# First norm and the convolution's norm turned unscaled, with the row scales applied along tokens; the last two down tiles taken by halves of columns

**Profile.** One profiled execution on the slowest core, in us unless ns is written; L12 is line 12 of the kernel. 1 busy time (PEld: TensorE's weight loads), 2 busy tenths in 40 slices (PEclk: granted clock), 3 DMA queues, 4 the chain that ended last, 5 costly groups with the idle time before them and its releaser, 6 DMA issues.

```text
span 2456.9 us, 45173 instructions
## 1 busy us (share of the span) xinstructions
PE 2359.7 (96%) x15676; PEld 2112.0 (86%) x15676; DVE 1742.9 (71%) x3162; ACT 1350.2 (55%) x2520; POOL 42.0 (2%) x86
## 2 busy tenths in 40 slices
PE   8999999999999999899999999999999989998988
PEld 7889998999988888899999899988888867776866
DVE  4656998999755555675999899856556667765464
ACT  4545555777554545445444677645555536744533
POOL 1000000000000000000000000000000000000010
PEclk9999999999999999999999999999999999999999
DMA  6344555444566666455556444566665642344533
GB/s 227 121 143 151 179 171 163 147 139 144 170 193 195 190 194 191 145 179 173 179 170 174 144 143 143 170 194 190 212 187 176 190 122 83 95 159 138 159 110 120
DMA packets 136825, 397.45 MB, mean 162 GB/s; under 512 B 12304, under 2 KB 13520, under 8 KB 135920
## 3 DMA queue, kind: packets, MB, share of 16 engines
q1 hardware_dynamic: 134144, 384.97, 51.9%
q0 software_dynamic: 2544, 10.67, 1.3%
HBM read 394.54 MB, written 1.05 MB: 161 GB/s over the span
## 4 chain that ended last, share of the span: by engine, by line
PE 69%; DVE 24%; issue 4%; ACT 2%; POOL 0%; DMA 0%; DVEq 0%; ACTq 0%; POOLq 0%; SPq 0%
PE bank L968 28%; PE bank L952 14%; PE bank L838 11%; DVE wl L1582 8%; PE bank L844 7%; PE bank L981 4%; DVE arena L1786 1%; DVE arena L1787 1%; DVE arena L1789 1%; DVE arena L1788 1%; PE bank L905 1%; PE bank L893 1%; ACT wh L1233 1%; PE bank L878 1%; DVE arena L1785 1%
## 5 line engine op out<-in xcount | busy, mean ns | idle before, releaser
L1582 DVE TENSOR_TENSOR wl<-raw,wh 128x1024 fp32r<-128x1024 f32 (+1 forms) x732 | 893.8, 1222 | 516.1 <-ACT wh L1233 502.3
L1233 ACT ACTIVATE wh<-raw 128x1024 fp32r<-128x1024 f32 (+1 forms) x732 | 771.7, 1055 | 643.5 <-PE bank L968 340.1
L952 PE MATMUL bank<-xh,wh 128*128 128x256 f32 x2048 | 512.4, 288 | 0.0
L952 PE MATMUL bank<-xl,wh 128*128 128x256 f32 x2048 | 501.7, 283 | 0.0
L952 PEld LDWEIGHTS bank<-xh,wh 128*128 128x128 f32 x2048 | 392.0, 191 | 1.3 <-issue 0.2
L952 PEld LDWEIGHTS bank<-xl,wh 128*128 128x128 f32 x2048 | 392.8, 192 | 0.0
L952 PE MATMUL bank<-xh,wl 128*128 128x256 f32 x2048 | 293.2, 286 | 13.3 <-DVE wl L1582 13.3
L952 PEld LDWEIGHTS bank<-xh,wl 128*128 128x128 f32 x2048 | 262.8, 191 | 20.8 <-DVE wl L1582 19.2
L968 PE MATMUL bank<-wh,gl 128*128 128x512 f32 x1024 | 274.4, 390 | 1.7 <-DVE gl L1908 1.7
L968 PE MATMUL bank<-wh,gh 128*128 128x512 f32 x1024 | 274.1, 389 | 0.5 <-ACT gh L1391 0.5
L968 PE MATMUL bank<-wl,gh 128*128 128x512 f32 x1024 | 273.8, 389 | 0.0
(11 more groups left out here) (279 smaller groups left out, 2737.5 us busy)
## 6 DMA issues: line engine op xcount, KB each, us to landing
raw<-in_w_upT SPq DMA_DIRECT2D x256, 512.0 KB, 3.6
raw<-in_w_down SPq DMA_DIRECT2D x256, 512.0 KB, 4.3
raw<-in_l_w_in SPq DMA_DIRECT2D x84, 512.0 KB, 3.6
raw<-in_peer_w_query SPq DMA_DIRECT2D x32, 512.0 KB, 3.8
raw<-in_l_w_out SPq DMA_DIRECT2D x28, 512.0 KB, 3.7
raw<-in_attn_w_qkv SPq DMA_DIRECT2D x24, 512.0 KB, 4.3
raw<-in_conv_w_in SPq DMA_DIRECT2D x24, 512.0 KB, 3.8
arena<-in_na_bias POOLq DMA_DIRECT2D x4, 1024.0 KB, 5.9
```

The source lines that it names most:

```text
L952: last = pe.matmul(banks[b][:, 0:SEQ], lhsT=w[part][:, k, :], rhs=x_in[xp][:, k, :], start=(k == 0 and part == 0 and xp == 0), stop=(k == ...
L1233: act.activation(wh[:, n % SPLIT, 0:kts * cols], raw[:, n % RAW, 0:kts * cols], ACT.Copy)\
L1582: tt(wl[:, n % SPLIT, 0:kts * cols], raw[:, n % RAW, 0:kts * cols], wh[:, n % SPLIT, 0:kts * cols].bitcast(F32), ALU.subtract).then_inc(lo ...
```

**Starting point.**

| | before |
|---|---|
| time, median of 3 runs | 2457.4 us (2456.74 to 2458.54) |
| profiled execution: its own time, its span | 2458.76 us, 2456.9 us |
| granted TensorE clock, mean | 0.987 of full speed |
| busy: PE, DVE, ACT, POOL | 2359.7, 1742.9, 1350.2, 42.0 us (96%, 71%, 55%, 2%) |
| PE waits for the diagonal of a norm (L794 on L1609) | 15.8 us in 2 waits, the longest 10.2 us |
| PE waits for `wl` in the plain projections (L952 on L1582) | 13.3 us in 26 waits |
| PE waits for `gl` in the down tiles (L968 on L1908) | 1.7 us in 2 waits |

**Computes.**

```python
def rms_norm(x, gain):                      # rows are tokens, columns are features
    x32 = x.astype(jnp.float32)
    y = x32 * lax.rsqrt(jnp.mean(x32 * x32, axis=-1, keepdims=True) + RMS_EPS)
    return (y * gain.astype(jnp.float32)).astype(x.dtype)

def short_conv_mixer(h, w_in, w_conv, w_out):
    gate_b, gate_c, val = jnp.split(h @ w_in, 3, axis=-1)
    u = gate_c * val
    up = jnp.pad(u, ((0, 0), (1, 1), (0, 0)))
    conv = sum(up[:, j:j + s] * w_conv[j] for j in range(3))
    return (gate_b * conv) @ w_out

# first block, i = 0 (attention) and i = 1 (convolution), 256 tokens x 1024 features
hn = rms_norm(h, norm_mix[i])
h = h + (neighbourhood_attention(hn, ...) if i == 0 else short_conv_mixer(hn, ...))
h = h + peer_mixer(rms_norm(h, norm_ffn[i]), ...)   # 128 up tiles, gelu, 128 down tiles
# second block: an even and an odd layer and a last norm; not touched by the diff
```

**Change tried.** The first norm and the convolution's norm turn the unscaled rows (`turn` in place of `norm`). The squares move behind the splits on ScalarE, and the row scales reach the partitions as rows of tokens (`turn_rows`, a copy to `rows`) after the third weight unit of the projection. There they are multiplied along the tokens into queries and keys, by ScalarE's copy into the values, squared into the convolution's C gate (for C and value together), and once more into the convolution's sum (for the B gate). The last two down tiles of both peer layers do the first 512 columns of both tiles, then the second 512 columns of both; the first half is added to the residual at a semaphore of its own, and in the first layer the first two turns for the convolution follow the last tile but one. In the diff "..." stands for lines left out.

```diff
-SCALES = ("attn", "conv", "mem")
+SCALES = ("mem",)
-WO_TURN, OUT_TURN, EVEN_TURN, ROWS_AFTER = 30, 1, 2, 7
+WO_TURN, OUT_TURN, EVEN_TURN, ROWS_AFTER, ROWS_EARLY = 30, 1, 2, 7, 2
...
+            J.add("rows_attn", n == ROWS_EARLY, ring="other")
...
-        J.add("norm_conv", 4); J.add("conv_in", 12, own=False)
+        J.add("norm_conv", 2, ring="projection"); J.add("conv_in", 2, own=False, ring="projection")
+        J.add("norm_conv", 2, ring="projection"); J.add("rows_conv", ring="other")
+        J.next["projection"] += 2
+        J.add("conv_in", 10, own=False, ring="projection")
         J.add("conv_out", 4, own=False, ring="other"); J.add("norm_peer1", 2, ring="projection")
...
-        x_loaded = sem("x_loaded")
+        x_loaded = [sem(f"x{t}_loaded") for t in range(TT)]
+        half_done = sem("down_first_half_done")
         landed = [sem(f"raw{s}_landed") for s in range(RAW)]
         hi_ready, lo_ready = sem("unit_high_ready"), sem("unit_low_ready")
...
         token = small[:, 60:62]
+        rows, rows_squared = aux_view(6144, SEQ), aux_view(6400, SEQ)
         x_tmp = aux_view(0, 4, 4 * P)
         acts = view(0, N_KEYS, SEQ)
...
             for t in range(TT):
-                sp.dma_start(resid[:, t, :], d["x"][t * P:(t + 1) * P, :]).then_inc(x_loaded, 16)
+                sp.dma_start(resid[:, t, :], d["x"][t * P:(t + 1) * P, :]).then_inc(x_loaded[t], 16)
 
             def load(n):
                 src, kts, cols = units[n]
...
                 for g in groups:
                     j = take(f"norm_{name}", g)
                     t, k0 = g % 2, (g // 2) * 4
-                    pe.wait_ge(residual_ready, 4 * (RES[after] - 1) + g + 1)
+                    if after:
+                        pe.wait_ge(residual_ready, 4 * (RES[after] - 1) + g + 1)
+                    elif g == 0:
+                        pe.wait_ge(norm_loaded, 16 * 2)
+                    if not after:
+                        pe.wait_ge(x_loaded[t], 16)
                     for k in range(4):
                         last = pe.transpose(bank(j)[:, k * P:(k + 1) * P], resid[:, t, (k0 + k) * P:(k0 + k + 1) * P], ident[:])
                     done(last, j)
+
+            def turn_rows(job, name):
+
+                j = take(job, 0)
+                pe.wait_ge(row_scale, ROW_SCALES.index(name) + 1)
+                for t in range(TT):
+                    last = pe.transpose(bank(j)[:, t * P:(t + 1) * P], token[:, t:t + 1].to_broadcast([P, P]), ident[:])
+                done(last, j)
 
             def norm_parts(name):
 
...
                         down(k, i)
-                for t in range(N_KEYS - 4, N_KEYS):
-                    down(t, stop=(t == N_KEYS - 1))
+                for t in range(N_KEYS - 4, N_KEYS - 2):
+                    down(t)
+                pair = (N_KEYS - 2, N_KEYS - 1)
+                for h in range(2):
+                    for t in pair:
+                        g = [x[:, t % SPLIT, :] for x in (gh, gl)]
+                        for part in range(2):
+                            if h == 0:
+                                pe.wait_ge((hi_ready, lo_ready)[part], d0 + t + 1)
+                            w = (wh, wl)[part][:, (d0 + t) % SPLIT, :]
+                            for gp in range(2 - part):
+                                if h == 0 and part == 0:
+                                    pe.wait_ge((g_high, g_low)[gp], N_KEYS * layer + t + 1)
+                                for m in range(TT):
+                                    last = pe.matmul(banks[4 + 2 * m + h][:, :], lhsT=g[gp][:, m * P:(m + 1) * P],
+                                                     rhs=w[:, h * 512:(h + 1) * 512], start=False, stop=part == 1 and t == pair[1])
+                        if h == 1:
+                            last.then_inc(units_used, 1)
+                            if layer == 0 and t == pair[0]:
+                                turn("conv", "peer0", (0, 1))
+                        elif t == pair[1]:
+                            last.then_inc(half_done, 1)
                 unit[0] += 2 * N_KEYS
 
             def even_steps(c, u):
...
                         attention("om", OM, om_heads, head_base["om"], head_step(OM, k))
 
 
-            norm("attn")
+            turn("attn", None, range(4))
 
             def na_unit(n):
 
+                if n == ROWS_EARLY:
+                    turn_rows("rows_attn", "attn")
                 for k in na_steps(n):
                     kind, a = NA[k]
                     if (kind, a) == ("S", 0):
...
 
-            norm("conv")
-            project("conv_in", "TTTTTT", x_in, ready=norm_parts("conv"))
+            for c in range(6):
+
+                def conv_unit(u):
+                    if 4 * c + u == 0:
+                        turn("conv", "peer0", (2, 3))
+                    elif 4 * c + u == ROWS_EARLY:
+                        turn_rows("rows_conv", "conv")
+
+                project("conv_in", "T", x_in, k=2 * c, ready=norm_parts("conv"), after=conv_unit)
             for c in range(2):
                 project("conv_out", "N", conv_out, k=2 * c, ready=lambda k0: split_ready("conv", k0 // 2 + 1),
                         after=lambda u: c == 1 and u == OUT_TURN and turn("peer1", "conv", (0, 1)))
...
 
                 c, t = p // 2, p % 2
-                act.wait_ge(residual_ready, 4 * (RES[after] - 1) + p + 1)
+                if after:
+                    act.wait_ge(residual_ready, 4 * (RES[after] - 1) + p + 1)
+                else:
+                    act.wait_ge(x_loaded[t], 16)
                 act.activation(turn_squares[:, p], resid[:, t, c * 512:(c + 1) * 512], ACT.Square,
                                accum_out=small[:, 2 * t + c:2 * t + c + 1]).then_inc(squared, 1)
 
...
 
-            norm(resid, lambda p: act.wait_ge(x_loaded, 16 * TT), "qkv")
-            norm_split("attn")
+            norm_split("attn", some=(0, 1))
+            highs(first_unit["qkv"])
+            norm_split("attn", some=(2, 3))
+            for p in range(2):
+                squared_part(None, p)
+            highs(first_unit["qkv"] + 1)
+            for p in range(2, 4):
+                squared_part(None, p)
             for n in range(QKV_UNITS + 8):
                 highs(first_unit["qkv"] + n + 1)
                 c = n // 4
-                if n % 4 == 3 and c in (0, 3):
-                    for k in range(2):
-                        i = 4 * (c // 3) + 2 * k
-                        evac(na_q[:, i:i + 2, :].rearrange("p a b -> p (a b)"), J.of("qkv", 2 * c + k), scale=HEAD ** -0.5)
-                elif n % 4 == 3 and c in (2, 5):
+                if n % 4 == 3 and c in (2, 5):
+                    act.wait_ge(row_scale, ROW_SCALES.index("attn") + 1)
                     for t in range(TT):
-                        evac(na_v[:, t, c // 3 * CHUNK:(c // 3 + 1) * CHUNK], J.of("qkv", 2 * c + t))
+                        evac(na_v[:, t, c // 3 * CHUNK:(c // 3 + 1) * CHUNK], J.of("qkv", 2 * c + t), scale=token[:, t:t + 1])
                 attention("na", NA, na_heads, head_base["na"], na_steps(n))
                 split_x("na_oT", na_out, some=[g for g in range(4) if NA_JOINED[g] == n])
                 if n == WO_TURN - 1:
                     turnover("peer0", "wo", first_unit["qkv"] + WO_TURN, first_unit["query0"], x_raw)
                     break
             peer(0)
-            norm(resid, updated("peer0"), "conv_in")
-            norm_split("conv")
+            conv = first_unit["conv_in"]
+            highs(conv - 1)
+            norm_split("conv", some=(0, 1))
+            highs(conv)
+            for p in range(2):
+                squared_part("peer0", p)
+            highs(conv + 1)
+            norm_split("conv", some=(2, 3))
+            for p in range(2, 4):
+                squared_part("peer0", p)
             cT = view(C_C, KT, SEQ)
             for h in range(2):
                 for k in range(2):
...
                     norm_parts("mem", dst=mem_in_T)
                     gated_tiles(MEM_SPLIT, N_KEYS)
                 issued[0] = d0 + N_KEYS
+
+                def add_down(c, t):
+
+                    if c == 0:
+                        dve.wait_ge(half_done, layer + 1)
+                    else:
+                        dve.wait_ge(units_used, d0 + N_KEYS)
+                    r = resid[:, t, c * CHUNK:(c + 1) * CHUNK]
+                    updated(tt(r, banks[4 + 2 * t + c][:, :], r, ALU.add))
+
+                for t in range(TT):
+                    add_down(0, t)
+                if layer == 0:
+                    for g in range(2):
+                        whole("conv", g)
+                    for g in range(2):
+                        lower("conv", g, x_in)
+                lows(d0 + N_KEYS, 1)
+                add_down(1, 0)
                 if layer == 1:
-                    lows(first_unit["mem0"], 1)
-                dve.wait_ge(units_used, d0 + N_KEYS)
-                for c in range(2):
-                    for t in range(TT):
```

(81 more changed lines are left out.)

**After the run.** About level: a run takes 0.26% less time than it did.

| | before | after |
|---|---|---|
| time, median (12 runs each) | 2457.9 us (2454.19 to 2460.1) | 2451.86 us (2447.8 to 2453.03) |
| ratio, 95% interval | | 0.9974 [0.9965, 0.9982], that is 4.4 to 8.6 us less |
| profiled execution: its own time, its span | 2458.76, 2456.9 us | 2447.8, 2445.9 us |
| busy: PE, DVE, ACT | 2359.7, 1742.9, 1350.2 us | 2355.0, 1750.8, 1347.4 us |
| PE waits for the diagonal of a norm | 15.8 us in 2 | none |

The kernel is 6.0 us faster by the medians; forecast were 10.9 us and a range that ends at 2451, 0.9 us under the measured time. The profiled execution after is the fastest of its twelve, so the two spans, 11.0 us apart, overstate the change.

A forecast was written before the change was run, and what follows sets the result against it. The prediction took TensorE, 96% busy, to bound the kernel, so its standing time counts. From 2457.4 us it took 5 for the start and 7 for the convolution, added 1.1 for the second peer layer: 2446.5 us, range 2441.5 to 2451.

The forecast's parts named there:

- The start: First norm turned unscaled: first weight product at about 11.3 us, 6.4 us earlier; 5 us left as an estimate.
- the gains' landing: At the start, the unscaled turn needs only x, the identity and the gains, which land at about 7.4 us.
- given back behind it: Behind the start, the turn of the rows waits perhaps 1 us and costs 0.3 us.
- The convolution's first product: Before the convolution: first weight product allowed at about 995.2 us, 9.5 us earlier; 7 us left after costs.
- VectorE's added products in the convolution: Eight products of about 0.7 us, mostly in VectorE's idle time; together with a wait for the scales 1.2 us.
- a wait for the scales: In the convolution, waiting for the late row scales; counted within 1.2 us, 3 us in the slower case.
- the later turn: At the convolution's norm, turning later costs 1.0 us against the 9.5 us.
- the rows: In the convolution, the rows of tokens' scales cost 0.3 us against the 9.5 us.
- The half columns: Last two down tiles of both peer layers: a new 1.15 us wait for the low gate, nothing back in the second.
- The sum: Whole kernel: 2457.4 - 5 - 7 + 1.1 = 2446.5 us; chance of faster by over 0.2% 0.88.
- The strongest way to slower: Attention swallows the start's gain, added VectorE products, waits and turns lie exposed: 2461.8 us; chance of slower 0.03.

**Why the kernel became faster by less than forecast.**

The main cause of the 6.0 us is that TensorE stands shorter at the two norms that are now turned unscaled. The first weight product starts at 12.36 us instead of 17.70, and the first convolution product 7.07 us after the last low gate of the first peer layer (the last operand that VectorE makes for its down tiles) instead of 16.08. Of these 5.3 and 9.0 us, 7.8 are left at the first memory product (the first product behind the second peer layer): 4.6 from the start, 4.4 from the convolution, less 1.4 at the second peer layer's last tiles. The rest of the kernel is unchanged and adds or takes some us by how long TensorE stays at 1.2 GHz after its stands; the measured interval, 4.4 to 8.6 us, contains the 7.8. Measured a second time, the same two kernels were 8.4 us apart (2447.94 against 2456.32 us).

- **The start, forecast at 5 us:** 4.6. The forecast was that the gains' landing would set it and that the first product would come at 11.3; the mechanism held, but it came at 12.36, mostly because the turn's first group took 1.2 us instead of 0.5. The forecast's own terms add up to 12.35: the 1.06 us of the first weight's high part are listed but not in its 11.3. In the trace this part runs beside the subtractions (from 11.02 and 10.68 us), so that the agreement of 12.35 is luck. Less was given back behind it than forecast, 0.7 us instead of 1.3, and the two misses nearly cancel. In the five traces with the new start the attention's output projection begins 4.6 to 4.9 us earlier than before, and the last low gate of the first peer layer 4.6 to 6.6; the spread between them arises behind two stands of the attention, by the granted clock. With the start put back and the rest of the change kept, the kernel took 2454.78 us against 2455.82 before, no measurable gain; so by these runs most of the gain in time hangs on the start.
- **The convolution's first product, forecast 9.5 us earlier:** held, 9.0 us nearer to the last low gate, 0.5 short.
- **The step that failed: VectorE's added products in the convolution lie "mostly in its idle time", and with a wait for the scales cost 1.2 us.** With the later turn and the rows (of tokens' scales) 2.5 us were to stand against the 9.5; it is 4.6. The turn (1.03 us) and the rows (0.38) cost what was forecast, so 3.2 us are left for the 1.2, and 2.9 of them are four of the eight products: those that multiply the convolution's sum by the rows (0.69 us each, two in each half) sit on the way from the last tap of the convolution to its B gate (the product with `gate_b`). There VectorE has no idle time to spare: from 1026.09 to 1034.78 us it stands only twice, 0.2 us each, and the split of the result, ScalarE's next high parts and TensorE come behind it. With the row scale moved into the addition to the residual, TensorE's stands of 1.55 and 1.84 us became none and 0.40, and everything up to the memory product came 2.9 us earlier. The four products with the squared rows, with as much VectorE time, cost nothing measurable: without the other four, the convolution from its first product to the next peer norm is 1.7 us longer than before, which the turn, the rows and a stand of 0.40 us make up.
- **The half columns, forecast to cost 1.15 us of waiting:** the mechanism held, the size was 1.3 in the first layer (the first halves of its last two down tiles took 4.00 us for 2.7 of work) and 1.4 in the second, where nothing is bought with it. Putting both layers' tiles back whole didn't pay, though: 2454.55 us, ratio to before 0.9994 [0.9985, 1.0003]. The trace shows the convolution's first product 1.15 us later and TensorE at the low clock behind a stand of 2.87 us; it doesn't show all of the loss, as it is of the fastest execution, with a mean granted clock of 0.987 where the ten others have 0.985.
- **The sum, 10.9 us:** the direction was right, 0.26% faster by the medians (0.18 to 0.35% by the interval); the size was too large by the 2.6 us by which the convolution was over-forecast (2.0 of them the added products and the waits, 0.5 its first product), and by another 0.6 at the start and the second layer. What lies between 7.8 and the measured 6.0 is within the interval, and in the second measurement the medians are 8.4 us apart. It isn't shown to be an effect of the change; the same code behind the memory product took 514.7 to 519.3 us in eight traces.
- **The strongest way to slower,** that all added vector work lies exposed and the attention swallows the start's gain, didn't happen: 4.6 of the start's 5.3 us came through the attention, and only the products on the chain of the B gate were exposed.

With both misjudged terms removed (row scale in the addition, halves in the first layer only), the kernel took 2444.59 us against 2455.82, and the first memory product came 12.7 us earlier than before the change. So the two terms account for the shortfall up to there. In time this kernel gained 11.2 us by the medians (5.9 to 12.5 by the interval); how much of that the two terms bring, the runs' scatter leaves open.

**What to carry to other kernels.**

When a scale is moved behind a product, look for a place where an operation is passed anyway (an addition, an evacuation) on the far side of the chain, and don't price the new products by the engine's mean idle time: what counts is whether the next thing that the bounding engine waits for stands behind them. Halving the last tiles buys an early start only where something waits for the first half; elsewhere it only adds the wait for the last operand. A gain of some us is better read at a landmark in the trace than at the span, if unchanged code behind it varies by as much.

**What the runs showed of the hardware.**

TensorE's granted clock fell to 1.2 GHz not only after the long stands (5.1 us in the even layer) but in one execution also after a stand of 1.86 us (pairs of products of 1.05 us for about 3 us), while after the like stand of 1.84 us in another kernel it didn't fall. Ahead of the attention's output projection the same code stood 2.04 to 2.07 us in five traces; the first pair of products behind it took 1.19 us in two of them and 0.70 to 0.75 in three. Short stands so cost their length, and sometimes more, 1.6 us in the first of these cases. Executions of one kernel differ by this clock: with the last two down tiles whole, ten executions at a mean granted clock of 0.985 took 2453.99 to 2456.91 us and one at 0.987 took 2450.24. The 1.28 us table load of ScalarE sat behind the wait for the first transfer (it started at 5.90 us) when two semaphores were waited for, and ahead of it (0.74 us), where it costs nothing, when it was one.
